# First SwiGLU of an encoder layer: one more gate/up pair without block products, the first two units interleaved, early work moved off GpSimd

### Which function is being tuned?

```python
def rmsnorm(x, g):
    y = xf * rsqrt(mean(xf * xf, axis=-1) + RMS_EPS)
    return y * g
def swiglu(h, w_gate, w_up, w_down):
    return (silu(h @ w_gate) * (h @ w_up)) @ w_down

x = x + 0.5 * rmsnorm(swiglu(rmsnorm(x, g_ffn1_pre), w1_gate, w1_up, w1_down), g_ffn1_post)
h = rmsnorm(x, g_mix_pre)        # then z = h @ w_in, a pool mixer and a windowed attention on z
x = x + rmsnorm(concat(pool, attention) @ w_out, g_mix_post)
x = x + 0.5 * rmsnorm(swiglu(rmsnorm(x, g_ffn2_pre), w2_gate, w2_up, w2_down), g_ffn2_post)
```

### Which lines change?

- The second gate/up pair is computed plainly too, as units 3 and 4 from its four weight quarters; the block pairs begin with the third (`PAIR0`), and their PSUM banks start at 2.
- Unit 0 is loaded in two halves, and unit 1's load is issued behind the second x tile. TensorE takes units 0 and 1 in turn, input tile by input tile, unit 1 two tiles behind. The warm-up has 28 matmuls in place of 14, and the activation table is loaded by a small activation ahead of the data.
- The squares of x are all made on ScalarE and added on VectorE; the sums for the first block pair and T4 go to VectorE, the diagonal tiles and `rbc` to ScalarE. GpSimd keeps the power, and the sums S1 and S3 of the later pairs, as before, and of the third it had S2 and S4 as well, which VectorE takes now.
- The six sums of squares go to spare columns of bank 2 during unit 2, and the spread of the factor to the columns behind 344 of banks 0 to 5 in unit 3.

```diff
-WARM_UP = 14
+WARM_UP = 28
...
+NAT0 = TH + P
...
 PRODUCTS = (("A11", "B11"), ("S2", "T2"), ("S3", "T3"), ("S1", "T1"), ("A12", "B21"), ("A22", "T4"), ("S4", "B22"))
 NPROD = len(PRODUCTS)
+FIRST_BANK = 2
+PAIR0 = 2
...
-T_LO_ORDER = ("T2", "T3", "T1", "T4")
+T_SPLIT_ORDER = ("T2", "T3", "T1", "T4")
+PIECE_ORDER = ("A11", "A12", "A21", "A22")
...
 def sum_on_pool(j, w):
 
-    return j <= 2 or w in SUMS_ON_POOL
+    return j > PAIR0 and w in SUMS_ON_POOL
...
-                load(0)
+                for n in (0, 1):
+                    cols = slice(n * CH, (n + 1) * CH)
+                    sp.dma_start(raw(0)[:, cols], io["weights"][0, :, cols]).then_inc((first_in, raw_in[RAW_CELL[0]])[n], 16)
                 for k in range(DT):
                     sp.dma_start(x_raw[:, k, :], io["xT"][:, k, :]).then_inc(x_in[k], 16)
-                for u in range(1, PLAIN):
-                    load(u)
+                    if k == 1:
+                        load(1)
+                load(2)
...
                 def split_x():
-                    act.wait_ge(gain_in, 16)
-                    for k in range(DT):
+                    def x_square(k):
+                        act.activation(x_sq[:, k, :], x_raw[:, k, :], ACT.Square).then_inc(sq0_done, 1)
+
+                    def x_hi(k):
                         act.wait_ge(x_in[k], 16)
                         n = k // KH * 2
                         act.activation(x_ops[:, n:n + 2, 0, k % KH, :], halves(x_raw[:, k, :]), ACT.Copy, scale=g1_pre[:, k:k + 1])\
                             .then_inc(xhi_done, 1)
+
+                    act.wait_ge(gain_in, 16)
+                    x_hi(0)
+
+                    act.wait_ge(raw_in[RAW_CELL[0]], 16)
+                    act.activation(unit(0, 0)[:, CH:D], raw(0)[:, CH:D], ACT.Copy).then_inc(hi_done, 1)
+                    x_hi(1)
+                    x_square(0)
                     hi(1)
-                    for k in range(KH, DT):
-                        act.activation(x_sq[:, k, :], x_raw[:, k, :], ACT.Square).then_inc(sq0_done, 1)
+                    for k in range(2, DT):
+                        x_hi(k)
+                        if k in (3, 5):
+                            x_square(k // 2)
+                    x_square(3)
                     hi(2)
-
-                    act.wait_ge(sq0_pool, KH)
+                    for k in range(4, DT):
+                        x_square(k)
+
                     act.wait_ge(xlo_done, DT)
-                    act.wait_ge(sq0_done, DT - KH)
+                    act.wait_ge(sq0_done, DT)
                     for k in range(DT):
                         x = x_raw[:, k, :] if k < KH else x_raw[:, k, half(0)]
                         a = act.activation(x, x, ACT.Copy, scale=g1_pre[:, k:k + 1])
...
-                    hi(0)
+
+                    act.wait_ge(memsets, 1)
+                    act.activation(tok_sq[:, 0:1], neg_half[:, 0:1], ACT.Copy).then_inc(table_in, 1)
+                    act.wait_ge(first_in, 16)
+                    act.activation(unit(0, 0)[:, 0:CH], raw(0)[:, 0:CH], ACT.Copy).then_inc(first_hi, 1)
                     split_x()
-                    ops_hi(1, HI_ORDER)
+                    for w in PIECE_ORDER:
+                        pieces_in(act, 1, w)
+                        act.activation(op_part(1, w, 0), op_in(1, w), ACT.Copy).then_inc(op_hi, 1)
+
+                    act.wait_ge(r0_done, 1)
+                    act.wait_ge(const_in, 16 * N_CONST)
+                    for i in range(6):
+                        a = act.activation(diag0[:, i, :], ident[:, :], ACT.Copy, scale=r0[:, i:i + 1])
+                    a.then_inc(diag0_done, 1)
 
                     act.wait_ge(bc0_done, 1)
-                    for t in T_ORDER[:3]:
-                        sum_hi(t)
+                    for n in (0, 1):
+                        act.activation(rbc[:, n, 0:2 * P].rearrange("p (a b) -> p a b", b=P), ps[:, 3 * n:3 * n + 2, TH:TH + P], ACT.Copy)
+                        a = act.activation(rbc[:, n, 2 * P:TH], ps[:, 3 * n + 2, TH:TH + TH - 2 * P], ACT.Copy)
+                    a.then_inc(rbc0_done, 1)
+                    sum_hi("T2")
+                    sum_hi("T3")
 
                     act.wait_ge(gate_scaled, 1)
...
-
-                    act.wait_ge(used, PLAIN)
+                    ops_hi(2, HI_ORDER[:2])
+                    sum_hi("T1")
+                    ops_hi(2, HI_ORDER[2:])
+                    silu(1)
+
+                    act.wait_ge(used, PLAIN + 2)
                     sum_hi("T4")
-                    for j in range(1, JT):
...
                             ops_hi(j + 1, HI_ORDER[3:])
@@ -907,35 +959,32 @@
                 def t_step(ins):
                     ins.then_inc(t_raw, 1)
 
-                def first_norm():
+                def x_sums():
 
                     dve.wait_ge(x_scaled, 1)
                     for k in range(KH):
-                        if k == 1:
-                            dve.wait_ge(nat0_done, 1)
-                            dve.tensor_scalar(ms[:, 0:6], ps[:, 6, 0:6], 1.0 / D, RMS_EPS, ALU.mult, ALU.add).then_inc(ms0_done, 1)
                         x = x_raw[:, KH + k, half(1)]
                         a = dve.scalar_tensor_tensor(out=x, in0=x, scalar=g1_pre[:, KH + k:KH + k + 1], in1=x_raw[:, k, half(1)],
                                                      op0=ALU.mult, op1=ALU.subtract)
                     t_step(a)
-                    dve.wait_ge(r0_done, 1)
-                    dve.wait_ge(const_in, 16 * N_CONST)
-                    for i in range(6):
-                        a = dve.tensor_scalar(diag0[:, i, :], ident[:, :], r0[:, i:i + 1], None, ALU.mult)
-                        if i % 3 == 2:
-                            a.then_inc(diag0_done, 1)
                     dve.wait_ge(t_raw, 1)
                     t_step(dve.tensor_tensor(t_of["T1"], t_of["T1"], x_raw[:, 0:KH, half(0)], ALU.subtract))
-                    dve.wait_ge(bc0_done, 1)
-                    for n in (0, 1):
-                        a = dve.tensor_copy(rbc[:, n, :], ps[:, 7 - n, 0:TH])
-                    a.then_inc(rbc0_done, 1)
                     dve.wait_ge(t_raw, 2)
                     t_step(dve.tensor_tensor(t_of["T2"], t_of["T2"], t_of["T3"], ALU.add))
-                    dve.wait_ge(rbc0_done, 1)
+
+                def last_x_sum():
+
+                    dve.wait_ge(x_scaled, DT - KH + 1)
+                    dve.wait_ge(t_raw, 3)
+                    t_step(dve.tensor_tensor(t_of["T4"], t_of["T4"], t_of["T2"], ALU.subtract))
+
+                def pieces_lo(ws):
+                    for w in ws:
+                        pieces_up_to(dve, op_hi, w)
+                        dve.tensor_tensor(op_part(1, w, 1), op_in(1, w), op_part(1, w, 0).bitcast(F32), ALU.subtract).then_inc(op_lo, 1)
 
                 def sum_lo(t):
-                    dve.wait_ge(t_hi, T_ORDER.index(t) + 1)
+                    dve.wait_ge(t_hi, T_SPLIT_ORDER.index(t) + 1)
                     dve.tensor_tensor(x_op_of[t][:, 1], t_of[t], x_op_of[t][:, 0].bitcast(F32), ALU.subtract).then_inc(t_lo, 1)
...
-                        up = sqs[:, half(n)] if j else ps[:, gu_bank(2) + n, 0:TH]
+                        up = sqs[:, half(n)] if j >= PAIR0 else ps[:, gu_bank(2 * j + 2) + n, 0:TH]
...
-                    lo(0)
+
+                    dve.wait_ge(first_hi, 1)
+                    dve.tensor_tensor(unit(0, 1)[:, 0:CH], raw(0)[:, 0:CH], unit(0, 0)[:, 0:CH].bitcast(F32), ALU.subtract)\
+                        .then_inc(first_lo, 1)
                     for k in range(DT):
                         dve.wait_ge(xhi_done, k + 1)
                         n = k // KH * 2
                         dve.scalar_tensor_tensor(out=x_ops[:, n:n + 2, 1, k % KH, :], in0=halves(x_raw[:, k, :]),
                                                  scalar=g1_pre[:, k:k + 1], in1=x_ops[:, n:n + 2, 0, k % KH, :].bitcast(F32),
                                                  op0=ALU.mult, op1=ALU.subtract).then_inc(xlo_done, 1)
-                    lo(1)
-                    h0 = DT // 2
-                    for k in range(h0 + 1, DT):
-                        dve.wait_ge(sq0_done, k - h0 + 1)
-                        all_steps()
-                        step(dve.tensor_tensor(x_sq[:, h0, :], x_sq[:, h0, :], x_sq[:, k, :], ALU.add))
-                    all_steps()
-
-                    dve.wait_ge(sq0_pool, DT - 1)
-                    dve.tensor_tensor(sqs[:, :], x_sq[:, 0, :], x_sq[:, h0, :], ALU.add).then_inc(sq0_added, 1)
+                        if k == 0:
+                            dve.wait_ge(hi_done, 1)
+                            dve.tensor_tensor(unit(0, 1)[:, CH:D], raw(0)[:, CH:D], unit(0, 0)[:, CH:D].bitcast(F32), ALU.subtract)\
+                                .then_inc(lo_dve, 1)
+                        if k == 1:
+                            lo(1)
+                    dve.wait_ge(sq0_done, 4)
```

(193 more changed lines are left out.)

8 lines of the change are left out of this document (4 added, 4 removed).

### Where does the old version spend its time?

The page is one execution under the profiler, slowest core; times in us unless marked ns, Lnnn a source line. Parts: engine busy times, 40 slices in busy tenths (PEclk is TensorE's granted clock), DMA queues, the critical chain, the costliest instruction groups (busy, mean ns, idle before and its releaser), DMA issues.

```text
span 705.9 us, 12492 instructions; the slowest of 8 cores (698.0 to 705.9 us)
## 1 busy us (share of the span) xinstructions
PE 679.4 (96%) x4056; PEld 641.4 (91%) x4056; DVE 515.2 (73%) x721; ACT 340.8 (48%) x513; POOL 130.1 (18%) x110
## 2 busy tenths in 40 slices
PE   5789999999999999999999999999999999999986
PEld 5688999999999999999999999999888888788864
DVE  4999888788788788788633235764977645898884
ACT  4761433433433433455634324543654635987762
POOL 7572212212212212200001101422002000000000
PEclk8998999999999999999999999999999999999999
DMA  8411222222222222133555444446964077999991
GB/s 237 137 37 47 87 76 76 85 81 76 85 80 76 81 83 77 60 121 104 189 169 206 149 129 142 149 126 172 303 225 135 9 213 230 326 344 315 341 336 49
DMA packets 35664, 105.29 MB, mean 149 GB/s; under 512 B 4288, under 2 KB 4352, under 8 KB 35472
## 3 DMA queue, kind: packets, MB, share of 16 engines
q1 hardware_dynamic: 34416, 101.07, 43.6%
q10 hardware_dynamic: 592, 2.19, 1.1%
q0 software_dynamic: 592, 1.23, 0.8%
HBM read 103.60 MB, written 0.52 MB: 148 GB/s over the span
## 4 chain that ended last, share of the span: by engine, by line
PE 87%; DMA 4%; DVE 3%; issue 2%; ACT 1%; SPq 1%; POOL 0%; DVEq 0%; POOLq 0%; ACTq 0%
PE ps L1558 27%; PE ps L1560 26%; PE ps L1559 26%; PE ps L1711 3%; DMA raw<-weights_dram 2%; DMA plain_raw<-weights_dram 2%; PE ps L1717 1%; DVE slot L905 1%; SPq L505 1%; PE ps L1811 1%; PE ps L1823 1%; PE ps L1799 0%; PE ps L1600 0%; PE ps L1597 0%; DVE x_ops L1037 0%
## 5 line engine op out<-in xcount | busy, mean ns | idle before, releaser
L905 DVE TENSOR_TENSOR slot<-raw,slot 128x1024 fp32r<-128x1024 f32 x138 | 164.0, 1226 | 83.7 <-ACT slot L541 83.5
L1558 PE MATMUL ps<-x_ops,op 128*128 128x344 f32 x560 | 180.5, 322 | 3.5 <-DVE op L950 3.5
L1559 PE MATMUL ps<-x_ops,op 128*128 128x344 f32 x560 | 180.2, 322 | 0.0
L1560 PE MATMUL ps<-x_ops,op 128*128 128x344 f32 x560 | 180.1, 322 | 0.0
L541 ACT ACTIVATE slot<-raw 128x1024 fp32r<-128x1024 f32 x138 | 142.0, 1059 | 38.7 <-DMA raw<-weights_dram 34.5
L1558 PEld LDWEIGHTS ps<-x_ops,op 128*128 128x128 f32 x560 | 106.1, 189 | 4.2 <-issue 4.2
L1558 PE MATMUL ps<-h,slot 128*128 128x344 f32 x336 | 107.7, 321 | 0.6 <-DVE h L1029 0.4
L1560 PE MATMUL ps<-h,slot 128*128 128x344 f32 x336 | 107.5, 320 | 0.0
L1559 PE MATMUL ps<-h,slot 128*128 128x344 f32 x336 | 107.3, 319 | 0.0
L433 POOL TENSOR_TENSOR op_raw<-op_raw 128x512 f32<-128x512 f32 x44 | 72.1, 1641 | 187.1 <-DMA op_raw<-weights_dram 172.9
L1560 PEld LDWEIGHTS ps<-x_ops,op 128*128 128x128 f32 x560 | 106.0, 189 | 0.0
(11 more groups left out here) (213 smaller groups left out, 989.6 us busy)
## 6 DMA issues: line engine op xcount, KB each, us to landing
raw<-weights_dram SPq DMA_DIRECT2D x138, 512.0 KB, 8.6
op_raw<-weights_dram SPq DMA_DIRECT2D x80, 256.0 KB, 2.8
x_raw<-xT_dram SPq DMA_DIRECT2D x8, 344.0 KB, 9.8
x1T<-xT_dram SPq DMA_DIRECT2D x8, 344.0 KB, 3.9
plain_raw<-weights_dram SPq DMA_DIRECT2D x3, 512.0 KB, 12.4
band<-band_dram ACTq DMA_DIRECT2D x1, 1280.0 KB, 7.7
g_mix_post<-g_mix_post_dram ACTq DMA_DIRECT2D x1, 512.0 KB, 8.3
g_post<-g_ffn_post_dram POOLq DMA_DIRECT2D x1, 512.0 KB, 11.4
```

The costliest lines, as they stand in the source:

```text
L905: dve.tensor_tensor(unit(u, 1), raw(u), unit(u, 0).bitcast(F32), ALU.subtract).then_inc(lo_dve, 1)
L1558: pe.matmul(acc, s[0], m[0], start=first, stop=False)
L1559: pe.matmul(acc, s[0], m[1], start=False, stop=False)
L1560: return pe.matmul(acc, s[1], m[0], start=False, stop=last)
```

### How long did it take before?

| | value |
|---|---|
| time, median of 3 runs | 704.69 us (704.16 to 706.09) |
| the profiled execution | 707.44 us, span of its slowest core 705.9 us |
| spans of the eight cores | 698.0 to 705.9 us |
| mean granted TensorE clock, by core | 0.985 to 0.995 |
| TensorE busy | 679.4 us (96%) |
| VectorE, ScalarE, GpSimd busy | 515.2, 340.8, 130.1 us |
| chain that ended last | PE 87%, DMA 4%, DVE 3%, issue 2% |

### Faster or slower?

Run time went down by 1.3%.

The changed kernel takes 696.11 us (median of 4 runs, 694.97 to 696.94) against 705.17 us before (4 runs beside it): ratio 0.9867, 95% interval 0.9846 to 0.9888, so 1.3% faster. The profiled execution took 695.99 us; its cores span 689.7 to 694.3 us.

What follows compares the result with a forecast made beforehand. TensorE was taken to set the end. Savings of 7.5 us at the front and 2.2 at the second pair, less 1.5 for the clock, gave 8.2 us: 696.5 us, 8 times in 10 between 692.5 and 701.5.

Steps and rivals of the forecast that it cites:

- The cause at the front: Units 0 and 1, 12.6 to 28 us: GpSimd slows VectorE's splits of x; quieting it saves about 7.5 us.
- the weight loaded in between: At the front: the splits follow the data, some 1.5 us later because of this load.
- the fall of the clock: TensorE's clock falls in one of the remaining holes: 1.5 us taken off the saving.
- The longer warm-up: At the front: it covers TensorE's wait from 6.5 us on; part of the 7.5 us saved.
- The order of the units: At the front: TensorE has two units' matmuls per x tile; part of the 7.5 us saved.
- The second term: 44 to 60 us: TensorE runs on with a plain second pair; 5.8 − 1.9 − 1.7 = 2.2 us saved.
- a VectorE that comes late for the third pair: Third gate/up pair: VectorE expected 1 to 2 us late; 1.7 us taken off.
- the second loss: 44 to 60 us: TensorE loses 5.8 us while VectorE makes the first block pair's operands.
- The rival: Third pair: VectorE falls 8 us behind, clock drops, extra matmuls add: 706 us; chance of slower 0.03.

### Why the time came out as predicted, and what was wrong within it

**The main cause.** The kernel became 9.1 us faster (705.17 to 696.11 us) because TensorE waits less for VectorE in the first 60 us. The waits were at two places. One is the very front, where units 0 and 1, the first two blocks of 128 gate and up columns, follow VectorE's splits of x. The other is the wait for the operands of the first block product, which the change puts off by one gate/up pair. The measure for both is the start of the last block pair, a point behind all that changed, as the median of the cores: 306.9 us before, 297.6 after. With GpSimd kept busy beside VectorE and the two units one after the other it starts 3.6 us later than in the changed kernel. With the second gate/up pair put back as a block product it starts 6.0 us later. With all three undone it starts at 306.8 us, and the time is that of the kernel before (ratio 1.0014, interval 0.9991 to 1.0037).

**How the gain divides is less sure than its sum.** The traces before and after can also be compared directly. Units 0 and 1 ended at 35.2 to 40.0 us before (median of the cores 37.2) and at 28.7 to 32.3 us after (30.9). Of these 6.3 us 1.3 are the six small matmuls of the squares, which only moved behind, so 5.0 us were saved at the front and 4.3 between there and the third pair; the undone parts say 3.6 and 6.0. The runs don't settle which part is the larger.

**The total was right.** Predicted were 8.2 us saved and 696.5 us; measured 9.1 us and 696.11 us. That the rest of the kernel only shifts held: the start of the last block pair moved by 9.3 us, the median span by 9.4.

**The cause at the front was right, its size was not.** The prediction read VectorE's 2.00 us for a split of an x tile (0.92 at the least) as slowed by GpSimd. After the change all eight take 0.93 us, and GpSimd work on a spare tile alone brings them back to 1.85. The Trainium skill, SBUF — State Buffer, "SBUF: two separate sides", says that a VectorE operation with two SBUF inputs and a GpSimd operation that reads SBUF take one shared port pair in turn, each blocking the other for a whole instruction. The longer durations agree with that; whether the two engines took turns instruction by instruction was not looked at.

The term was put at 7.5 us saved, with units 0 and 1 ending near 28.5 us. They ended at 30.9 us, and 5.0 us were saved, or 3.6 by undoing it. Two things were sized wrongly in that step. First, the weight loaded in between was to hold the tiles of x up by some 1.5 us; the last tile's high part started 2.2 us later (median of the cores 19.4 instead of 17.2 us). On the slowest core TensorE stood 3.01 us for the third x tile, until 16.46, and the chain of waits leads from there to unit 1's 512 KB, which are loaded ahead of that tile:

```profile
2.92 10.01 DMA plain_raw<-weights_dram
13.01 1.07 ACT plain L559
14.17 1.16 DVE plain L957
15.38 0.94 DVE x_ops L1089
16.46 0.62 PE ps L1611
```

The splits of unit 1 in this chain are hardly to blame, as ScalarE, done with its own, stood 0.34 us for the tile itself:

```profile
14.41 0.87 ACT L568 ACTIVATE x_ops<-x_raw,g_pre 128x688 fp32r<-128x688 f32 x1 [0.34 <-DMA x_raw<-xT_dram]
```

The tile's high part was made at 15.28 us, and VectorE, busy with unit 1's low part, was free 0.1 us after it. So it is the order of loading that made the wait.

Second, the clock fell behind such waits: on this core the matmuls then started 0.29 us apart, at the 1.2 GHz level, until about 22 us. From 12 to 24 us this is core 6, and below it core 1, which never left the 2.4 GHz level:

```profile
12.00:24.00 12.00, 8.72 (x38) 8.49 (x39) 8.52 (x10) 10.06 (x13) 0.00 (x0) 0.72 1.00 315
12.00:24.00 12.00, 9.83 (x61) 9.60 (x62) 9.71 (x10) 11.37 (x16) 0.00 (x0) 1.00 0.98 321
```

Core 1 had no wait longer than 1.6 us here and ended units 0 and 1 at 28.7 us, as forecast; core 6 ended them at 32.3. On the median core 12 matmuls started at the lower level, which cost 1.6 us (12 × 0.13). That is the fall of the clock for which the prediction took off 1.5 us: it came, and at the front. The longer warm-up, counted on to cover the wait, had ended by 9.6 us; with 14 instead of 28 matmuls the last block pair started at 296.3 us, no later.

**The order of the units was thought to matter and doesn't, by itself.** The prediction said that TensorE has two units' matmuls per tile to work on. Without taking them in turn the last block pair starts 0.3 us earlier, so nothing is lost that can be measured; with GpSimd busy the order holds the damage at 1.6 us in place of 3.6. A quiet GpSimd and units in turn are two cures for one loss, and the change has both.

**The second term was too small.** The prediction saw that the wait from 44 to 60 us was VectorE making the first block pair's operands and that a plain pair would run meanwhile, at a price of 12 matmuls, 1.9 us. That mechanism was right. It put the saving at 2.2 us, because it took off another 1.7 us for a VectorE that comes late for the third pair as well. That term measured nothing: in the changed kernel no core's TensorE waits there. Without it the sum gives 3.9 us; the traces show 4.3, and the undone pair measured 6.0. On core 6 VectorE starts on that pair's first two weight splits at 56.82 us and is through the first about 57.5, TensorE takes the pair's first matmul at 57.76, as their timelines show:

```profile
56.82 1.28 DVE L999 TENSOR_TENSOR op<-op_raw,op 128x512 fp32r<-128x512 f32 x2
```

```profile
57.76 0.40 PE L1611 MATMUL ps<-x_ops,op 128*128 128x344 f32 x1
```

This is not owed to TensorE's being later than forecast. On core 1 it reaches the third pair 3.6 us sooner, at 54.16, and VectorE's splits start 3.6 us sooner too, at 53.23. VectorE's work in this part waits for TensorE's own small norm matmuls, here for the factor that TensorE spreads, and so moves with it:

```profile
45.28 1.65 DVE L1053 TENSOR_TENSOR gtmp<-ps,rbc 64x688 f32<-64x688 f32 x2 [0.96 <-ACT rbc L648]
```

One part of the second loss the prediction did not name. In the kernel before GpSimd worked beside VectorE here too (core 4):

```profile
44.55 2.38 DVE L950 TENSOR_TENSOR op<-op_raw,op 128x512 fp32r<-128x512 f32 x1
46.86 2.68 DVE L939 TENSOR_TENSOR x_ops<-x_raw,x_ops 128x1376 fp32r<-128x1376 f32 x1
49.47 1.75 DVE L950 TENSOR_TENSOR op<-op_raw,op 128x512 fp32r<-128x512 f32 x1
56.92 0.68 DVE L950 TENSOR_TENSOR op<-op_raw,op 128x512 fp32r<-128x512 f32 x1
46.35 8.59 POOL L433 TENSOR_TENSOR op_raw<-op_raw 128x512 f32<-128x512 f32 x4
```

Three weight splits and two splits of x sums took 6.0 us longer than the same operations take alone (0.68 and 1.58 us).

**That the total was hit was luck.** The prediction's sum 7.5 + 2.2 − 1.5 = 8.2 stands against 9.3 us by the traces and 3.6 + 6.0 = 9.6 by the undone parts. The front with its clock term, 6.0, measured 5.0 or 3.6; the pair, 2.2, measured 4.3 or 6.0. The errors went opposite ways.

**The rival didn't come about.** It had VectorE 8 us behind at the third pair. Giving VectorE the squares' adds, the weight sums and the last sum of x quarters lengthened its list, but each operation got shorter beside a quiet GpSimd: the splits of the x sums took 1.58 us each, where two of the four took about 2.7 before.

```profile
L988 DVE TENSOR_TENSOR x_ops<-x_raw,x_ops x4: 1574/1580/1583, 46.9 to 62.8; 128x1376 fp32r<-128x1376 f32 x4
```

**What stays open.** The run with the block product put back has an order of its own for the norm, the sums and the PSUM banks, not that of the kernel before; its 6.0 us hold whatever that order costs, such as VectorE's 2.46 us of waiting for the norm's factor. How much GpSimd's work beside VectorE cost between 44 and 60 us in the kernel before was not measured by itself. The run with the block product shows only that TensorE waits 4.21 us there without slowed splits; its last 1.70 us of waiting lie behind slowed ones. That all three undone give the time of the kernel before shows that they make up the gain, not that they make it in the same way as before. Loading the third x tile ahead of unit 1 wasn't tried.
